# The first slices of the activations and of the weights as one array with one row per partition

## What was changed

xT is no longer an array of its own. The host lays, for each of the eight channel groups, its 256 columns and the 512 columns of weights that it meets side by side as 128 rows of 768 float32 (3 KB a row, 384 KB in all); these eight slices stand at the head of one flat array, and blocks 4 and on follow. Eight transfers in place of ten bring xT and blocks 0 to 3 into a tile `begin`, on which the later memory tiles `memx` and `memtok` now lie. Blocks 0 to 3 no longer pass through the ring, so that it begins with blocks 4 to 11, none of which waits for a buffer.

```diff
-XT_PARTS = (0, 1, 2, 4, 6, DT)
+SLICE = 2 * P + HALF
...
-RING = [n for n in range(BLOCKS) if n // 2 not in AHEAD_PAIRS]
+RING = [n for n in range(HALVED, BLOCKS) if n // 2 not in AHEAD_PAIRS]
...
-             ("early", [P, DT, 2 * P], F32), ("memx", [P, DT, M], F32), ("memtok", [P, MT, D], F32),
+             ("begin", [P, DT * SLICE], F32),
...
+        first = begin[:, :].rearrange("p (k n) -> p k n", k=DT)
+        memx = begin[:, 0:DT * M].rearrange("p (k m) -> p k m", k=DT)
+        memtok = begin[:, DT * M:DT * M + MT * D].rearrange("p (t n) -> p t n", t=MT)
...
+        def early(kt):
+            return first[:, kt, 0:2 * P]
+
+        def early_half(n, k):
+            return first[:, 2 * n + k, 2 * P:SLICE]
+
+        def laid(n, count):
+
+            at = DT * P * SLICE + (n - HALVED) * P * BLOCK
+            return weights[at:at + count * P * BLOCK].rearrange("(a p n) -> p a n", a=count, p=P)
...
-            def fetch_xT(n):
-                part = slice(XT_PARTS[n], XT_PARTS[n + 1])
-                sp.dma_start(early[:, part, :], xT[:, part, :]).then_inc(xT_in[n], 16)
-
-            for k in range(2):
-                fetch_xT(k)
-                sp.dma_start(raw[:, 0, hs(k)], weights[0, :, hs(k)]).then_inc(half_in[k], 16)
-            for n in range(1, HALVED):
-                fetch_xT(n + 1)
-                sp.dma_start(raw[:, n, :], weights[n, :, :]
-                             ).then_inc(first_in[n], 16)
-            for k, n in list(enumerate(RING))[HALVED:]:
+            for kt in range(DT):
+                sp.dma_start(first[:, kt, :], weights[kt * P * SLICE:(kt + 1) * P * SLICE].rearrange("(p n) -> p n", p=P)
+                             ).then_inc(first_in[kt], 16)
+            for k, n in enumerate(RING):
                 fetch(k)
...
             for kt in range(2 * HALVED):
                 n, k = divmod(kt, 2)
-                if kt in XT_PARTS:
-                    e.wait_ge(xT_in[XT_PARTS.index(kt)], 16)
-                high(0, kt, early[:, kt, :])
-                if n == 0:
-                    e.wait_ge(half_in[k], 16)
-                elif k == 0:
-                    e.wait_ge(first_in[n], 16)
-                e.activation(wsp[:, n, 0, hs(k)], raw[:, n, hs(k)], ACT.Copy).then_inc((half_high, high_made)[k], 1)
+                e.wait_ge(first_in[kt], 16)
+                high(0, kt, early(kt))
+                e.activation(wsp[:, n, 0, hs(k)], early_half(n, k), ACT.Copy).then_inc((half_high, high_made)[k], 1)
...
+        slices = [np.concatenate([xT[:, kt, :], blocks[kt // 2, :, hs(kt % 2)]], 1) for kt in range(DT)]
+        stream_of = np.concatenate([np.concatenate([a.reshape(-1) for a in slices]), blocks[HALVED:].reshape(-1)])
```

More of the change, by code:

```diff
@@ L128, in tok, with build @@
     return slice(t * P, (t + 1) * P)
-def build(nc, x, xT, mem, memT, weights, consts, places, final_gain, out):
+def build(nc, x, mem, memT, weights, consts, places, final_gain, out):
     with ExitStack() as ctx:
@@ L167, in build @@
             [("ahead_values", [P, 2, BLOCK], F32)])
-        (sil, act, actT, early, memx, memtok, hot, inrange, rep,
+        (sil, act, actT, begin, hot, inrange, rep,
          qtok, att, qT, pt, xqT, kz, vv, cv, ktok, gc, rbc, cuw, cuv, ahead_pad, ahead_weights, ahead) = overlay(
             [("sil", [P, 2, 2, FC], F32), ("act", [P, 2, 2, FC], F32), ("actT", [P, 2, 2, 2 * FC], F32R),
-             ("early", [P, DT, 2 * P], F32), ("memx", [P, DT, M], F32), ("memtok", [P, MT, D], F32),
+             ("begin", [P, DT * SLICE], F32),
              ("hot", [P, KPR, P], F32R), ("inrange", [P, KPR * P], BF16), ("rep", [P, 2, KPR * P], BF16)],
@@ L200, in build @@
         raw_in = [sem(f"raw_in{n}") for n in range(RAW)]
-        half_in = [sem(f"half_in{k}") for k in range(2)]
-        first_in = {n: sem(f"first_in{n}") for n in range(1, HALVED)}
-        xT_in = [sem(f"xT_in{n}") for n in range(len(XT_PARTS) - 1)]
+        first_in = [sem(f"first_in{kt}") for kt in range(DT)]
         half_high, half_low = sem("half_high"), sem("half_low")
@@ L333, in fetch @@
                     sp.wait_ge(*lows(RING[k - RAW]))
-                sp.dma_start(raw[:, k % RAW, :], weights[RING[k], :, :]).then_inc(raw_in[k % RAW], 16)
+                sp.dma_start(raw[:, k % RAW:k % RAW + 1, :], laid(RING[k], 1)).then_inc(raw_in[k % RAW], 16)
             def fetch_ahead(k):
@@ L338, in fetch_ahead @@
                 n = 2 * AHEAD_PAIRS[k]
-                sp.dma_start(ahead[:, 2 * k:2 * k + 2, :], weights[n:n + 2, :, :].rearrange("a p n -> p a n")
+                sp.dma_start(ahead[:, 2 * k:2 * k + 2, :], laid(n, 2)
                              ).then_inc(ahead_in[k], 16)
-            def fetch_xT(n):
-                part = slice(XT_PARTS[n], XT_PARTS[n + 1])
-                sp.dma_start(early[:, part, :], xT[:, part, :]).then_inc(xT_in[n], 16)
-            for k in range(2):
-                fetch_xT(k)
-                sp.dma_start(raw[:, 0, hs(k)], weights[0, :, hs(k)]).then_inc(half_in[k], 16)
-            for n in range(1, HALVED):
-                fetch_xT(n + 1)
-                sp.dma_start(raw[:, n, :], weights[n, :, :]
-                             ).then_inc(first_in[n], 16)
-            for k, n in list(enumerate(RING))[HALVED:]:
+            for kt in range(DT):
+                sp.dma_start(first[:, kt, :], weights[kt * P * SLICE:(kt + 1) * P * SLICE].rearrange("(p n) -> p n", p=P)
+                             ).then_inc(first_in[kt], 16)
+            for k, n in enumerate(RING):
                 fetch(k)
@@ L423, in fetch_home @@
                 n = 2 * AHEAD_PAIRS[k]
-                pool.dma_start(home[name][:, :, :], weights[n:n + 2, :, :].rearrange("a p n -> p a n")
+                pool.dma_start(home[name][:, :, :], laid(n, 2)
                                ).then_inc(ahead_in[k], 16)
@@ L823, in keep @@
                         turn, slot = divmod(RING.index(n), RAW)
-                        e.wait_ge(raw_in[slot], 16 * (turn + (slot >= HALVED)))
+                        e.wait_ge(raw_in[slot], 16 * (turn + 1))
                     if n >= SPLIT:
@@ L1154, in _ @@
                 n, k = divmod(kt, 2)
-                low(0, kt, early[:, kt, :])
+                low(0, kt, early(kt))
                 e.wait_ge((half_high, high_made)[k], n + 1)
-                e.tensor_tensor(wsp[:, n, 1, hs(k)], raw[:, n, hs(k)], wsp[:, n, 0, hs(k)].bitcast(F32), ALU.subtract
+                e.tensor_tensor(wsp[:, n, 1, hs(k)], early_half(n, k), wsp[:, n, 0, hs(k)].bitcast(F32), ALU.subtract
                                 ).then_inc((half_low, low_made)[k], 1)
@@ L1527, in launch_arrays @@
         "mem": tokens(mem[0]), "memT": channels(mem[0]),
-        "weights": blocks,
         "final_gain": np.tile(final_norm.reshape(1, D), (P, 1)),
@@ L1539, in launch_arrays @@
                                  pos_k.reshape(2, P).T], 1)
-        yield {"x": tokens(near), "xT": channels(near), **same, "places": places}
-INPUTS = ("x", "xT", "mem", "memT", "weights", "consts", "places", "final_gain")
+        xT = channels(near)
+        slices = [np.concatenate([xT[:, kt, :], blocks[kt // 2, :, hs(kt % 2)]], 1) for kt in range(DT)]
+        stream_of = np.concatenate([np.concatenate([a.reshape(-1) for a in slices]), blocks[HALVED:].reshape(-1)])
+        yield {"x": tokens(near), **same, "weights": stream_of, "places": places}
+INPUTS = ("x", "mem", "memT", "weights", "consts", "places", "final_gain")
 def kernel(**inputs):
```

## What the kernel has to compute

```python
def rms_norm(x, g):
    return x * lax.rsqrt(jnp.mean(x * x, axis=-1, keepdims=True) + EPS) * g

def swiglu_ffn(h, w_gu, w_down):
    gate, up = jnp.split(h @ w_gu, 2, axis=-1)
    return (jax.nn.silu(gate) * up) @ w_down

x = x + 0.5 * swiglu_ffn(rms_norm(x, ffn1_norm), ffn1_w_gu, ffn1_w_down)   # 1024 -> 2 x 2816 -> 1024
# then window attention and a gated convolution, cross attention into 256 memory tokens,
# a second SwiGLU of the same size, and a last RMSNorm
```

## The kernel as it stood

| | |
|---|---|
| time, median of 3 | 508.1 us (507.29 to 510.64) |
| profiled execution: time, span of its slowest core | 508.08 us, 506.5 us |
| spans of the eight cores | 504.4 to 506.5 us |
| TensorE busy | 491.4 us, 97% of the span |
| VectorE, ScalarE busy | 383.2 us (76%), 331.8 us (66%) |
| DMA | 125.67 MB, mean 248 GB/s |
| chain that ended last | TensorE 88%, DMA 3%, issue 2%, SyncE's queue 2% |

### One profiled run, no edit

One profiled execution on the slowest core, in us unless ns is written; L12 is line 12 of the kernel. 1 busy time (PEld: TensorE's weight loads), 2 busy tenths in 40 slices (PEclk: granted clock), 3 DMA queues, 4 the chain that ended last, 5 costly groups with the idle time before them and its releaser, 6 DMA issues.

```text
span 506.5 us, 8366 instructions; the slowest of 8 cores (504.4 to 506.5 us)
## 1 busy us (share of the span) xinstructions
PE 491.4 (97%) x2528; PEld 415.0 (82%) x2528; DVE 383.2 (76%) x494; ACT 331.8 (66%) x471; POOL 40.0 (8%) x72
## 2 busy tenths in 40 slices
PE   6889999999999999999999999999999999999995
PEld 5668888888888888888999888889788878888883
DVE  2687747766987877566988986986934879998983
ACT  3676444346455444487887888767855789888883
POOL 0103200110110000101122001200000100000000
PEclk9899999999999999999999999999999999999998
DMA  7999998448556746628976689699899999987951
GB/s 167 325 314 268 307 286 257 119 171 265 162 164 216 232 133 218 207 83 270 302 248 235 200 292 279 213 337 332 256 322 344 332 319 327 308 286 252 332 202 43
DMA packets 35163, 125.67 MB, mean 248 GB/s; under 512 B 4208, under 2 KB 4592, under 8 KB 34736
## 3 DMA queue, kind: packets, MB, share of 16 engines
q1 hardware_dynamic: 31920, 114.57, 69.2%
q0 software_dynamic: 2912, 10.23, 7.9%
q10 hardware_dynamic: 288, 0.34, 0.2%
HBM read 124.53 MB, written 0.59 MB: 247 GB/s over the span
## 4 chain that ended last, share of the span: by engine, by line
PE 88%; DVE 3%; DMA 3%; issue 2%; SPq 2%; ACT 1%; DVEq 0%; ACTq 0%
PE bank L446 25%; PE bank L448 25%; PE bank L447 25%; PE bank L486 4%; DMA raw<-in_weights 3%; PE bank L487 2%; PE bank L512 1%; DVE wsp L1106 1%; PE bank L669 1%; PE bank L549 1%; SPq L344 1%; PE bank L567 1%; PE bank L773 1%; PE bank L655 1%; PE bank L754 1%
## 5 line engine op out<-in xcount | busy, mean ns | idle before, releaser
L827 ACT ACTIVATE wsp<-raw 128x1024 fp32r<-128x1024 f32 x204 | 212.8, 1059 | 97.7 <-PE bank L448 85.3
L1106 DVE TENSOR_TENSOR wsp<-raw,wsp 128x1024 fp32r<-128x1024 f32 x204 | 241.4, 1228 | 17.8 <-ACT wsp L827 16.8
L446 PE MATMUL bank<-wsp,hT 128*128 128x512 f32 x376 | 149.7, 398 | 6.1 <-DVE wsp L1157 4.6
L448 PE MATMUL bank<-wsp,hT 128*128 128x512 f32 x376 | 147.4, 392 | 0.0
L447 PE MATMUL bank<-wsp,hT 128*128 128x512 f32 x376 | 147.0, 391 | 0.0
L446 PEld LDWEIGHTS bank<-wsp,hT 128*128 128x128 f32 x376 | 71.0, 189 | 23.4 <-issue 9.4
L448 PEld LDWEIGHTS bank<-wsp,hT 128*128 128x128 f32 x376 | 70.9, 189 | 15.2
L447 PEld LDWEIGHTS bank<-wsp,hT 128*128 128x128 f32 x376 | 71.1, 189 | 13.9
L446 PE MATMUL bank<-wsp,actT 128*128 128x512 f32 x132 | 53.5, 406 | 0.0
L448 PE MATMUL bank<-wsp,actT 128*128 128x512 f32 x132 | 52.1, 395 | 0.0
L447 PE MATMUL bank<-wsp,actT 128*128 128x512 f32 x132 | 52.1, 394 | 0.0
(11 more groups left out here) (188 smaller groups left out, 580.3 us busy)
## 6 DMA issues: line engine op xcount, KB each, us to landing
raw<-in_weights SPq DMA_DIRECT2D x207, 512.0 KB, 7.2
ahead<-in_weights SPq DMA_DIRECT2D x3, 1024.0 KB, 13.4
rep<-rel_dram POOLq DMA_DIRECT2D x32, 64.0 KB, 5.9
xs<-in_x SPq DMA_DIRECT2D x1, 1024.0 KB, 18.5
memtok<-in_mem POOLq DMA_DIRECT2D x1, 1024.0 KB, 11.5
memx<-in_memT POOLq DMA_DIRECT2D x1, 1024.0 KB, 15.9
ahead_bias<-in_weights POOLq DMA_DIRECT2D x1, 1024.0 KB, 12.4
ahead_keys<-in_weights POOLq DMA_DIRECT2D x1, 1024.0 KB, 11.8
```

The costliest lines, as they stand in the source:

```text
L446: pe.matmul(o, lhs[0], rhs[0], start=start, stop=False)
L448: return pe.matmul(o, lhs[1], rhs[0], start=False, stop=stop)
L827: e.activation(wsp[:, n % SPLIT, 0, :], come(n), ACT.Copy).then_inc(high_made, 1)
L1106: e.tensor_tensor(wsp[:, n % SPLIT, 1, :], come(n), wsp[:, n % SPLIT, 0, :].bitcast(F32), ALU.subtract).then_inc(low_made, 1)
```

## Expected

The first 38 us were taken as bound by arriving data; 1.84 MB in 6.1 us instead of 8 would land xs about 2 us earlier, so 508.1 - 2.1 = 506.0 us, between 503.2 and 508.2.

## Measured

The kernel needs nearly the same time, 0.49% less.

| | before | after |
|---|---|---|
| time, median of 10 runs | 508.4 us | 506.01 us |
| ratio, 95% interval | | 0.9951 (0.9937 to 0.9964) |
| profiled execution: time, span of its slowest core | 508.08 us, 506.5 us (core 0) | 506.34 us, 504.7 us (core 6) |
| mean of the spans of the eight cores | 505.2 us | 502.9 us |
| TensorE busy on the slowest core | 491.4 us | 490.0 us |

The kernel became faster by 0.5%, some 2.5 us. In some executions a few cores show a lower granted clock and the time is longer; the ratios leave these out, and the profile with xs requested later, in which cores 4 and 5 are at 0.94, is read on the other six cores.

The account below looks back on a forecast made before the run.

Parts of the forecast that it names:

- Where the kernel is bound, and that an early microsecond lasts: First 38 us bound by arriving data, TensorE nearly always busy from about 40 us; a microsecond won early should last.
- The size, 2.1 us and 506.0 us: Early loads: 1.84 MB in 6.1 us at 300 GB/s instead of 8 us; 508.1 - 2.1 = 506.0 us.
- The reason for the low rate: First 12 us: 154 GB/s with nearly half the packets under 2 KB; rows of 3 KB would give an estimated 300 GB/s.
- The wait that ends last: ScalarE waits for xs until 30.36 us; an untouched 7.5 us chain leads to the transposes, which move to near 35.8.
- The stall of 3.69 us and the clock: TensorE waiting for block 1, then clock 0.81: most of 5 us could come back, but the xs wait decides what is kept.
- The slower end: Early loads: xs lands 2 us later, time about 510 us; chance 0.05 was for slower by over 1%.

## Review

### Why the prediction was right in its time and wrong in two of its steps

The main cause of the gain: xT was read as parts cut out of rows of 8 KB in DRAM, and as these parts came in, the whole stream sagged to between 190 and 278 GB/s over 4 us on every core, with the DMA engines 90 to 100% busy all the while, and the sixteen shares in which a block of weights lands came further apart. In the changed kernel, where each transfer is one piece, no core is below 267 GB/s in the same windows, and block 5 of the weights, on which the chain to the first transposes hangs, is complete at 19.6 us in the mean over the cores and not at 22.0. With the old ten transfers, block 0's halves still cut out of rows of 4 KB and the xT parts laid out in one piece each, the kernel took 0.9955 (0.9937 to 0.9974) of the time before; with everything else of the new layout and only the xT parts left in 8 KB rows it took 0.9999 (0.9988 to 1.0011). The whole change measured 0.9951 (0.9937 to 0.9964).

- **Where the kernel is bound, and that an early microsecond lasts: right.** The prediction said that the first 38 us wait for data and that TensorE is busy from 40 us on. Over the eight cores the first transposes of the activations came 2.41 us earlier in the mean, and the spans were 2.34 us shorter; behind the transposes both kernels take about 468.7 us.
- **The size, 2.1 us and 506.0 us: right, in part by luck.** The sum took 1.84 MB as 8 us before (230 GB/s) and 6.1 us at 300 GB/s; that is 1.9 us, of which it made 2.1. Measured were 506.01 us, and a start of the chain that is 2.4 us earlier. But the 1.84 MB are those of the slowest core; the other seven had 2.10 to 2.55 MB by 12 us, and the mean rose from 2.29 MB to 2.60. At 300 GB/s the rate alone is thus an estimated 1.0 us. The rest of the 2.4 us, which the sum did not have, is in the shares of block 5, whose first lands 1.2 us earlier and whose last 2.4 us.
- **The reason for the low rate: wrong.** The prediction put it down to packets under 2 KB, and the cure to rows of 3 KB. With the old transfers of 1, 2 and 4 KB a row, each in one piece, the ratio was 0.9950 (0.9932 to 0.9968), as good as the change. With the 3 KB rows spread 8 KB apart, the rate was 122 to 219 GB/s between 4 and 8 us, against 218 to 244 with the same rows in one piece, and about half of the gain was gone by the mean of the eight spans (505.0 us against 503.9, and 506.0 before on that chip); the ratio was 0.9966 (0.9950 to 0.9983). The trace before had the hint: an undisturbed packet takes 46 ns with 1 KB and 159 ns with 4 KB, nearly in proportion to its bytes. The Trainium skill (DMA: Bandwidth & Descriptors, Specifications) has transfers at line rate from 512 B on; these medians agree to within some 15%, at 22 GB/s an engine for 1 KB and 26 for 4 KB.
- **The wait that ends last: wrong.** The prediction had xs start the chain to the first transposes, 7.5 us behind its landing. That distance varies from 6.77 to 8.74 us over the cores. The constant one, 12.07 or 12.08 us on 14 of 16 cores, runs from VectorE's first work on the tokens' positions, which begins right behind the split of block 5; the chain of waits goes through it too. With xs requested one block later, it came 1.6 us later and the transposes 0.4 us, now 6.76 or 6.77 us behind xs on five of six cores: xs had 1.1 us to spare in the mean, and none on core 0 of the changed kernel. (The slowest core lost 1.2 us in that run, the mean span 0.4; the difference is not explained.) The sum held all the same, since block 5 and xs stand in one queue behind the same bytes: over the cores the one chain starts 2.4 us earlier, the other 2.3.
- **The stall of 3.69 us and the clock: right that they do not count.** On core 0 both are gone, yet the six cores that had no half clock before gained 1.7 to 2.4 us at the transposes too. Only on core 1 of the kernel before (clock 0.72 between 16 and 24 us) was TensorE itself the last to come, 0.36 us behind the positions' chain. Core 0 gained most, 4.7 us, but a program is as slow as its slowest core, and that is now core 6, which gave 1.1 us back at a later wait for a block.
- **The slower end, by the earlier requests for blocks 8 to 11, a first matmul that waits for a whole slice, or a rate set by eight cores starting at once: did not come.** With the waits of those requests put back the ratio was 0.9941 (0.9925 to 0.9956), the same within its interval; the first matmul on weights began at 7.7 us in the mean, against 7.6 before; and the eight cores start at once in both kernels, with the better rate in the second.

Why reading parts of long rows is slow stays open: no run tells whether it is the distance of the rows, the way the 16 engines share them out, or the other cores reading alike at the time. The Trainium skill (DMA: Bandwidth & Descriptors, Latency and other measured facts) tells of copies between HBM tensors whose rate falls by half as the distance from row to row grows from 512 KiB to 4 MiB, and advises contiguous tiles, among other cures. No run here has such distances; the loss here was measured at 8 KB.

### What to carry to other kernels

Where a kernel starts by waiting for its first bytes, lay each early transfer out on the host as one piece of DRAM; packing different arrays into one row, fewer transfers and longer rows added nothing here beyond that which the noise would show. To find the wait that ends last, take the same two events on all eight cores: here the distance that stayed the same to a hundredth of a microsecond belonged to the chain that binds, and the one that varied had slack wherever it was above its shortest value. When a wait is for a whole transfer, look at its last share and not only at the rate.

### What the runs showed of the hardware

- Eight cores that each read 128-partition tiles of 1 or 2 KB out of rows of 8 KB fell to 157 to 278 GB/s over 4 us, at a DMA share of 0.88 to 1.00; with the same tiles out of one piece each it was 302 to 358 GB/s in those windows, and 263 to 335 where the weights' halves were in one piece as well. On cores 0 and 4 of the kernel before, packets of 2 KB then took some 230 to 410 ns in the mean over half a microsecond, against a median of 84 ns.
- The sag did not come on all cores at once: in the kernel before it came from 8 to 12 us on five cores, and from 12 to 16 us on the other three. The sixteen shares of a 512 KB block requested behind the early ones then landed over 5.2 to 7.6 us on the five cores and over 1.8 to 2.1 us on the three.
- On core 0 of the kernel before, the granted clock was 0.81 between 16 and 24 us, behind a wait of TensorE of 3.69 us; in the changed kernel, where the wait was gone, it was 1.00 there.
